# Weights copied once to bf16 in DRAM, and later weight loads moved from the GpSimd queue to the SyncE queue

## The chip, the cores and the metric

The kernel runs on all 8 cores of one Trainium2 chip. Every core runs the same program on its own slice of the input and nothing is exchanged between cores. The metric is the device time in microseconds of the slowest core; several runs are taken and their median is given. A profile of one execution on the slowest core (core 4) belongs to the kernel.

Engines in the text: TensorE (PE in rows; PEld is its weight loading), VectorE (DVE), ScalarE (ACT), GpSimd (POOL) and SyncE (SP). Two of them issue the DMAs of this kernel: GpSimd's go to the queue that the profile calls software_dynamic (q0), SyncE's to hardware_dynamic (q1).

## The reference

One layer of a hybrid decoder on x of shape (2, 8192, 1024), float32. Each sub-layer is wrapped in RMSNorm before and after:

```python
x = x + 0.5 * rms_norm(swiglu(rms_norm(x, ffn1_pre_g), ffn1_w_gu, ffn1_w_down), ffn1_post_g)
y = hybrid_mixer(rms_norm(x, mix_pre_g), w_in, ...)      # RG-LRU channels || sliding-window attention, then w_o
x = x + rms_norm(y, mix_post_g)
x = x + 0.5 * rms_norm(swiglu(rms_norm(x, ffn2_pre_g), ffn2_w_gu, ffn2_w_down), ffn2_post_g)
```

`swiglu` multiplies by a 1024 x 5632 matrix (gate and up) and by a 2816 x 1024 matrix (down). The RG-LRU is a recurrence over the sequence, so a core that owns a later part of the sequence has to compute FFN 1 and the recurrence of the tokens before it as well. All weights come in as float32; the matmuls take bf16.

## The kernel before, in words

**Tiles.** Each core works on 16 tiles of 512 tokens. Twelve tiles (`npre`) are only there to bring the recurrence's state up to date: FFN 1 and the LRU part of the mixer (4 of the 14 blocks of `win`). The last four (`o0` to `o3`) are the core's own: whole mixer, FFN 2, and the store. Activations lie transposed in SBUF, 128 channels by 512 tokens.

**Weights.** No weight stays in SBUF. Every use is loaded anew into a ring of 5 slots by `wload` (line 250, the DMA at line 252), a DMA issued by GpSimd that reads float32 in DRAM and writes bf16 in SBUF. An FFN on one tile takes 22 loads of `wgu` (step j: 8 matmuls for the gate, 8 for up) and then 8 loads of `wd` (step m: 22 matmuls). A load waits until TensorE has finished with the block that lay in its slot, that is the fifth load before it. In all there are 440 loads of `wgu`, 160 of `wd`, 106 of `win` and 32 of `wo`.

**x and the output.** SyncE issues only the loads of x (line 558; four blocks b of 128 tokens a tile into two staging buffers `xst`, then TensorE transposes of line 566, seen in the rows at line 116) and the stores of the output (line 594; TensorE transposes, two ACT copies into `xst` at line 590, then the DMA). The x load of block b = 2 waits for the transposes of block 0, since they share a buffer. A store waits for the ACT copies, and those for the transposes.

**What sets the order.** `Sched.add` appends every operation to one list. `emit` (lines 72 to 141) splits the list by engine and keeps its order on each: an engine, and so its DMA queue, carries out its operations strictly in the order in which they were added, and a wait of one holds back all that follow on that engine. The list is made by generators that `interleave` merges (lines 654 to 658): after each step of the main generator (an FFN, one step being one `wgu` or `wd` block), one step of the side generator (`ratio` 2: two steps) is taken. For the first 12 tiles the main is FFN 1 of tile t, and the side is the residual of tile t-1, the x loads and the norm of tile t+1, and then the LRU of tile t-1 (lines 675 to 682). For the own tiles the combinations are written out by hand (lines 683 to 694). The stores of `o0`, `o1` and `o2` (`ST`) are the side of an FFN: one store block after each step (lines 688, 689 and 692); the first two are followed by the x loads of a later tile. The stores of `o3` stand alone at the end.

Waits on DMAs go by one semaphore for each ring slot; `op.sigval` is the count at which an operation is done.

Of the kernel before, what the change touches and what calls it, by code (L numbers as in the profile page):

```python
# [8 lines left out]
BF16 = mybir.dt.bfloat16  # L9
# [5 lines left out]
NJ = DFF // 128  # L15
# [4 lines left out]
EPS = 1e-6  # L20
NSLOT = 5
PIPELINE = True
SLOT_ELEMS = 2816

V_F1PRE, V_F1POST, V_MIXPRE, V_MIXPOST, V_F2PRE, V_F2POST = 0, 8, 16, 24, 32, 40
# [8 lines left out]
class Sched:  # L34

    def __init__(self):
        self.ops = []
        self.lastw = {}
        self.readers = {}

    def add(self, eng, fn, reads=(), writes=(), stream=None):
        op = Op()
# [29 lines left out]
    def emit(self, nc, stack, final_streams):  # L72
        engs = ["pe", "act", "dve", "pool", "sp"]
        esem = {e: stack.enter_context(nc.semaphore("sem_" + e)) for e in engs}
        ssem = {}
        cnt = {e: 0 for e in engs}
        scnt = {}
        for op in self.ops:
            if op.stream is not None:
                if op.stream not in ssem:  # L80
                    ssem[op.stream] = stack.enter_context(nc.semaphore("st_" + op.stream))
                    scnt[op.stream] = 0
                scnt[op.stream] += 16
                op.sigval = scnt[op.stream]
            elif op.sig:
                cnt[op.eng] += 1
                op.sigval = cnt[op.eng]
        waited = {e: {} for e in engs}
        per = {e: [] for e in engs}
        for op in self.ops:  # L90
            w = waited[op.eng]
            need = {}
            for y in op.deps:
                s = ssem[y.stream] if y.stream is not None else esem[y.eng]
                key = id(s)
                if y.sigval > w.get(key, 0) and y.sigval > need.get(key, (None, 0))[1]:
                    need[key] = (s, y.sigval)
            for key, (s, v) in need.items():
                w[key] = v
                op.waits.append((s, v))  # L100
            per[op.eng].append(op)
        block = stack.enter_context(nc.Block())

        self.pe_tags = []

        class _Cnt:
            def __init__(self, e):
                self.e, self.n = e, 0

            def matmul(self, *a, **k):  # L110
                self.n += 1
                return self.e.matmul(*a, **k)  # L112

            def transpose(self, *a, **k):
                self.n += 1
                return self.e.transpose(*a, **k)  # L116

        def run(e, name):
            ce = _Cnt(e) if name == "pe" else e
            for op in per[name]:  # L120
                for (s, v) in op.waits:
                    e.wait_ge(s, v)
                if name == "pe":
                    n0 = ce.n
                ins = op.fn(ce)
                if name == "pe":
                    self.pe_tags.append((op.tag, n0, ce.n))
                if op.stream is not None:
                    ins.then_inc(ssem[op.stream], 16)
                elif op.sig:  # L130
                    ins.then_inc(esem[name], 1)
            if name == "sp":
                for st in final_streams:
                    if st in ssem:
                        e.wait_ge(ssem[st], scnt[st])

        block.tensor(lambda e: run(e, "pe"))
        block.scalar(lambda e: run(e, "act"))
        block.vector(lambda e: run(e, "dve"))
        block.gpsimd(lambda e: run(e, "pool"))  # L140
        block.sync(lambda e: run(e, "sp"))


def build_program(npre=12, nown=NOWN, stop_after="all"):
    ntiles = npre + nown
    nc = bass.Bass("TRN2", target_bir_lowering=False)
# [4 lines left out]
    win = dt_in("win", [14, 128, 1024])  # L151
# [3 lines left out]
    masks_d = dt_in("masks", [128, 3 * 128])  # L155
    ident_d = dt_in("ident", [128, 128])
    out = nc.dram_tensor("out", [nown * NT, D], F32, kind="ExternalOutput").ap()

    S = Sched()
    stack = contextlib.ExitStack()  # L160
    with stack:
# [85 lines left out]
        S.add("act", lambda e: e.activation(out=esink[:], in_=vec[:, V_SINK:V_SINK + 4], func=AF.Exp),  # L247
              reads=["vec"], writes=["esink"])

        def wload(src_ap, nel):  # L250
            slot = nxt("slot", NSLOT)
            S.add("pool", lambda e: e.dma_start(out=ring[slot][:, 0:nel], in_=src_ap, max_dma_last_dim=4096),  # L252
                  writes=[("ring", slot)], stream="ring%d" % slot)
            return slot

        def sumsq_squares(src_fn, src_keys, nchunks):
            sis = []
# [71 lines left out]
        def gen_ffn_main(which, par):  # L329
            hn = hnf[par]  # L330
            hk = [("hnf", par, k) for k in range(8)]
            for j in range(NJ):
                slot = wload(wgu[which][j], 2048)
                bg = nb()
                bu = nb()

                def mm(e, slot=slot, bk=bg, off=0):
                    for k in range(8):
                        ins = e.matmul(ps[bk][:], lhsT=ring[slot][:, k * 256 + off:k * 256 + off + 128], rhs=hn[:, k, :],
                                       start=(k == 0), stop=(k == 7))  # L340
                    return ins
                S.add("pe", mm, reads=[("ring", slot)] + hk, writes=[("ps", bg)])
                S.add("pe", lambda e, mm=mm, slot=slot, bu=bu: mm(e, slot, bu, 128), reads=[("ring", slot)] + hk,
                      writes=[("ps", bu)])
                gi = nxt("sg", 2)
                S.add("act", lambda e, bg=bg, gi=gi: e.activation(out=sg[gi][:], in_=ps[bg][:], func=AF.Sigmoid),  # L346
                      reads=[("ps", bg)], writes=[("sg", gi)])
                S.add("dve", lambda e, bg=bg, gi=gi: e.tensor_tensor(out=sg[gi][:], in0=ps[bg][:], in1=sg[gi][:],  # L348
                                                                    op=ALU.mult),
                      reads=[("ps", bg), ("sg", gi)], writes=[("sg", gi)])  # L350
                S.add("dve", lambda e, bu=bu, gi=gi, j=j: e.tensor_tensor(out=act[:, j, :], in0=ps[bu][:], in1=sg[gi][:],  # L351
                                                                         op=ALU.mult),
                      reads=[("ps", bu), ("sg", gi)], writes=[("act", j)])
                yield

            def down(m):
                slot = wload(wd[which][m], 2816)
                bk = nb()

                def mm(e, lo=0, hi=NJ):  # L360
                    for kk in range(lo, hi):
                        ins = e.matmul(ps[bk][:], lhsT=ring[slot][:, kk * 128:(kk + 1) * 128], rhs=act[:, kk, :],
                                       start=(kk == 0), stop=(kk == NJ - 1))
                    return ins
                sp = NJ - 4
                S.add("pe", lambda e: mm(e, 0, sp), reads=[("ring", slot)] + [("act", kk) for kk in range(sp)],
                      writes=[("ps", bk)])
                S.add("pe", lambda e: mm(e, sp, NJ), reads=[("ring", slot)] + [("act", kk) for kk in range(sp, NJ)],
                      writes=[("ps", bk)])
                return bk  # L370
            yield from gen_outproj(down, y, "y", SSB1)

        def proj_chunk(n):
            slot = wload(win[n], 1024)
            bk = nb()

            def mm(e):
                for k in range(8):
                    ins = e.matmul(ps[bk][:], lhsT=ring[slot][:, k * 128:(k + 1) * 128], rhs=hnm[:, k, :],
                                   start=(k == 0), stop=(k == 7))  # L380
                return ins
            S.add("pe", mm, reads=[("ring", slot)] + [("hnm", k) for k in range(8)], writes=[("ps", bk)])
            return bk
# [65 lines left out]
        def gen_kv_proj():  # L449
# [2 lines left out]
            S.add("act", lambda e: e.activation(out=kT[:, 128:128 + NT], in_=ps[bk][:], func=AF.Copy),  # L452
                  reads=[("ps", bk)], writes=["kT"])
            yield
            slot = wload(win[13], 1024)
            bv = nb()

            def mm(e):
# [67 lines left out]
        def gen_mixer_tail(par):  # L526
# [10 lines left out]
                yield  # L537

            def oproj(m):
                slot = wload(wo[m], 1024)  # L540
                bk = nb()

                def mm(e):
                    for kk in range(8):
                        ins = e.matmul(ps[bk][:], lhsT=ring[slot][:, kk * 128:(kk + 1) * 128], rhs=hnm[:, kk, :],
                                       start=(kk == 0), stop=(kk == 7))
                    return ins
                S.add("pe", mm, reads=[("ring", slot)] + [("hnm", k) for k in range(8)], writes=[("ps", bk)])
                return bk
# [121 lines left out]
        else:  # L671
            A1 = lambda t: gen_ffn_main(0, t % 2)
            ST = lambda t: gen_store_x(t - npre, t % 2)
            run(gen_A0(0))
            for t in range(npre):
                side = []
                if t >= 1:
                    side.append(gen_Bhead(t - 1))
# [116 lines left out]
```

## Time and profile before

| what | value |
|---|---|
| median of 3 runs | 3502.29 us (3494.32 to 3798.65) |
| the profiled execution, its own time | 3493.6 us |
| its span on core 4, first to last instruction | 3492.1 us |
| spans of the eight cores | 3474.2 to 3492.1 us |
| mean granted TensorE clock of the cores | 0.931 to 0.937 |
| TensorE busy | 2951.4 us (85%) |
| ScalarE, VectorE, GpSimd busy | 46%, 44%, 15% |
| DMA bytes landed, mean over the span | 427.31 MB, 122 GB/s |

The profiled execution's own time is 1.5 us above its span: that is what lies around the span. It is 8.7 us (0.25%) under the median. A busy share is over the whole span; matmuls are pipelined, so busy time is not time at peak. A DMA's MB is what it writes: a `wgu` load of 1 MB of float32 counts as 512 KB.

### The profile page before, as it was taken

Reading aid. Unit: us, or ns where it says so; the run is one execution under the profiler, and the core shown is the slowest. Engines: PE = TensorE matmul, PEld = TensorE weight load, DVE = VectorE, ACT = ScalarE, POOL = GpSimd, SP = SyncE. Lnnn points to the kernel's source line nnn. Section 1 sums busy time; section 2 is a strip of 40 time slices with the busy share of each in tenths; the row PEclk is TensorE's granted clock in tenths of the full one; section 3 lists DMA queues with packets and bytes.
Section 4 is the critical chain, followed back from the end, with each engine's and each line's share of the span. In section 5 each row is a group of like instructions: output and inputs, shape, how many; then the busy total and the mean of one; then the engine's idle time right before and its main releaser. Section 6 shows DMA issues by size and latency. Waiting matters only on the chain.

```text
span 3492.1 us, 41016 instructions; the slowest of 8 cores (3474.2 to 3492.1 us)
## 1 busy us (share of the span) xinstructions
PE 2951.4 (85%) x12994; PEld 1317.8 (38%) x13256; DVE 1546.7 (44%) x2378; ACT 1614.2 (46%) x2384; POOL 507.0 (15%) x744
## 2 busy tenths in 40 slices
PE   6999999989999889999999867766797985875787
PEld 3444443434444344443444322322343432332333
DVE  3264544655445454554545353443332244254252
ACT  3255454554544545545554464364322255345322
POOL 1111111111111111111111111110111110110110
PEclk9999999999999999999999988887899997987999
DMA  8998989889798898978978654653787964663676
GB/s 151 148 153 126 150 134 137 147 126 155 129 142 138 133 150 131 144 132 134 151 125 134 100 93 64 95 96 55 129 147 146 143 108 65 92 97 58 92 135 111
DMA packets 236335, 427.31 MB, mean 122 GB/s; under 512 B 13280, under 2 KB 95456, under 8 KB 236128
## 3 DMA queue, kind: packets, MB, share of 16 engines
q0 software_dynamic: 224320, 382.61, 73.2%
q1 hardware_dynamic: 11808, 42.07, 3.6%
q8 instruction: 114, 1.87, 0.2%
q14 instruction: 93, 0.76, 0.1%
HBM read 798.81 MB, written 8.39 MB: 231 GB/s over the span
## 4 chain that ended last, share of the span: by engine, by line
PE 60%; DVE 16%; ACT 15%; issue 6%; DMA 3%; DVEq 0%; ACTq 0%; SPq 0%; another core or an unknown queue 0%; POOLq 0%
PE ps L112 58%; DVE s_xc L404 2%; DVE s_y L319 2%; DMA s_xst<-xs 2%; ACT s_sq L261 2%; DVE s_sg L348 2%; PE ps L116 2%; DVE s_act L351 2%; DVE s_hnm L288 2%; DVE s_dn L520 2%; ACT L346 1%; ACT L426 1%; DVE s_hseq L439 1%; ACT s_sg L346 1%; ACT L276 1%
## 5 line engine op out<-in xcount | busy, mean ns | idle before, releaser
L112 PE MATMUL ps<-s_hnf,s_ring 128*128 128x512 bf16 x6889 | 1637.6, 393 | 153.4 <-DVE s_ycat L521 62.1
L112 PEld LDWEIGHTS ps<-s_hnf,s_ring 128*128 128x128 bf16 x7040 | 704.3, 101 | 1036.4 <-issue 291.2
L112 PE MATMUL ps<-s_act,s_ring 128*128 128x512 bf16 x3452 | 790.4, 382 | 41.0 <-DVE s_act L351 34.7
L348 DVE TENSOR_TENSOR s_sg<-ps,s_sg 128x512 f32<-128x512 f32 x440 | 303.2, 689 | 1015.6 <-ACT s_sg L346 907.2
L252 POOL DMA_DIRECT2D s_ring<-wgu x440 | 309.7, 704 | 1663.2 <-PE ps L112 1423.8
L112 PEld LDWEIGHTS ps<-s_act,s_ring 128*128 128x128 bf16 x3520 | 345.5, 98 | 462.6 <-issue 57.3
L346 ACT ACTIVATE s_sg<-ps 128x512 f32<-128x512 f32 x440 | 259.7, 594 | 267.5 <-PE ps L112 250.2
L351 DVE TENSOR_TENSOR s_act<-ps,s_sg 128x512 bf16<-128x512 f32 x440 | 304.4, 692 | 99.5 <-PE ps L112 67.4
L112 PE MATMUL ps<-s_hnm,s_ring 128*128 128x512 bf16 x1036 | 260.5, 396 | 75.8 <-DVE s_ycat L521 43.1
L299 ACT ACTIVATE s_y<-ps 128x512 f32<-128x512 f32 x160 | 94.9, 593 | 416.1 <-PE ps L112 416.1
L112 PE MATMUL ps<-s_sq,s_ones 128*128 128x512 bf16 x504 | 185.9, 413 | 98.3 <-ACT s_sq L261 59.0
L346 ACT ACT_TABLE_LOAD x139 | 178.3, 1283 | 152.8 <-PE ps L112 150.6
L252 POOL DMA_DIRECT2D s_ring<-wd x160 | 119.3, 745 | 700.0 <-PE ps L112 682.6
L261 ACT ACTIVATE s_sq<-s_xT 128x512 bf16<-128x512 f32 x288 | 162.8, 624 | 78.6 <-DVE s_xT L325 77.5
L407 ACT ACTIVATE s_xcb<-s_xc 128x512 bf16<-128x512 f32 x64 | 40.3, 629 | 334.3 <-DVE s_xc L404 334.3
L112 PEld LDWEIGHTS ps<-s_hnm,s_ring 128*128 128x128 bf16 x1064 | 105.6, 100 | 211.3 <-issue 96.2
L404 DVE SCALAR_TENSOR_TENSOR s_xc<-s_xl,s_vec,s_xc 128x512 f32<-128x512 f32 x192 | 144.2, 751 | 20.7 <-DVE s_xc L400 0.9
L319 DVE SCALAR_TENSOR_TENSOR s_y<-s_y,s_gh,s_rs 128x512 f32<-128x512 f32 x160 | 107.8, 747 | 82.8 <-ACT s_rs L278 82.8
L570 ACT ACTIVATE s_xT<-ps 128x512 f32<-128x512 f32 x128 | 72.9, 596 | 149.2 <-PE ps L116 113.5
L435 DVE TENSOR_TENSOR s_i_t<-s_i_t,s_m_t 128x512 f32<-128x512 f32 x64 | 44.3, 692 | 215.5 <-ACT s_m_t L431 215.5
L288 DVE SCALAR_TENSOR_TENSOR s_hnf<-s_xT,s_vec,s_rs 128x512 bf16<-128x512 f32 x160 | 107.8, 746 | 68.1 <-ACT s_rs L278 68.1
L112 PEld LDWEIGHTS ps<-s_sq,s_ones 128*128 128x128 bf16 x512 | 50.3, 98 | 208.5 <-issue 171.3
(83 smaller groups left out, 1819.7 us busy)
## 6 DMA issues: line engine op xcount, KB each, us to landing
s_ring<-wgu POOLq DMA_DIRECT2D x440, 512.0 KB, 7.6
s_ring<-wd POOLq DMA_DIRECT2D x160, 704.0 KB, 9.6
s_xst<-xs SPq DMA_DIRECT2D x64, 512.0 KB, 7.7
s_ring<-win POOLq DMA_DIRECT2D x106, 256.0 KB, 5.6
s_ring<-wo POOLq DMA_DIRECT2D x32, 256.0 KB, 4.5
out<-s_xst SPq DMA_DIRECT2D x16, 512.0 KB, 8.0
s_wgb<-wg POOLq DMA_DIRECT2D x1, 256.0 KB, 6.7
s_masks<-masks POOLq DMA_DIRECT2D x1, 96.0 KB, 8.9
```

The source lines that it names most:

```text
L112: return self.e.matmul(*a, **k)
L116: return self.e.transpose(*a, **k)
L252: S.add("pool", lambda e: e.dma_start(out=ring[slot][:, 0:nel], in_=src_ap, max_dma_last_dim=4096), writes=[("ring", slot)], stream="ring% ...
L261: S.add("act", lambda e, k=k, si=si: e.activation(out=sq[si][:], in_=src_fn(k), func=AF.Square), reads=[src_keys[k]], writes=[("sq", si)])
L288: S.add("dve", lambda e, k=k: e.scalar_tensor_tensor(out=dst[:, k, :], in0=xt[:, k, :], scalar=vec[:, gcol + k:gcol + k + 1], in1=rs[ri][: ...
L299: S.add("act", lambda e, m=m, bk=bk: e.activation(out=ybuf[:, m, :], in_=ps[bk][:], func=AF.Copy), reads=[("ps", bk)], writes=[(ykey, m)])
L319: S.add("dve", lambda e, k=k: e.scalar_tensor_tensor(out=ybuf[:, k, :], in0=ybuf[:, k, :], scalar=gh[:, ghcol + k:ghcol + k + 1], in1=rs[r ...
L346: S.add("act", lambda e, bg=bg, gi=gi: e.activation(out=sg[gi][:], in_=ps[bg][:], func=AF.Sigmoid), reads=[("ps", bg)], writes=[("sg", gi)])
L348: S.add("dve", lambda e, bg=bg, gi=gi: e.tensor_tensor(out=sg[gi][:], in0=ps[bg][:], in1=sg[gi][:], op=ALU.mult), reads=[("ps", bg), ("sg" ...
L351: S.add("dve", lambda e, bu=bu, gi=gi, j=j: e.tensor_tensor(out=act[:, j, :], in0=ps[bu][:], in1=sg[gi][:], op=ALU.mult), reads=[("ps", bu ...
L404: S.add("dve", lambda e, k=k: e.scalar_tensor_tensor(out=xc[:], in0=xl[:, c, k:k + NT], scalar=cw(k), in1=xc[:], op0=ALU.mult, op1=ALU.add ...
L570: S.add("act", lambda e, bk=bk, half=half, b=b: e.activation(out=xt[:, half * 4:(half + 1) * 4, b * 128:(b + 1) * 128], in_=ps[bk][:].rear ...
```

## The change: what it does

Six DRAM tensors of bf16 are added, one for each weight tensor. `precast` adds, on GpSimd, one DMA for each block that reads the float32 block in DRAM and writes the bf16 block in DRAM; it waits for nothing. The copies of `wgu1`, `wd1` and `win` (22 + 8 + 14 = 44) are added to the list after the x loads and norm of tile 0 and ahead of the first weight load of tile 0; those of `wgu2`, `wd2` and `wo` (22 + 8 + 8 = 38) ahead of the first weight load of tile 2. All copies of a group add to one semaphore, and `emit` gives each of them the group's final count, so whoever reads one block waits for the whole group.

`wload` now takes a name and a block number. For a name in `bf_ok` the load is issued by SyncE, reads the bf16 copy and waits for its group, beside the wait for the slot; otherwise it is GpSimd's DMA as before. From tile 2 on that holds for `wgu1`, `wd1` and `win`, from tile 5 on for the rest. So 30 + 34 = 64 weight loads of tiles 0 and 1 stay where they were and the other 674 move to SyncE's queue, at the place that they have in the list between the x loads and the stores. The arithmetic is unchanged.

```diff
--- before.py
+++ after.py
@@ -20,6 +20,7 @@
 EPS = 1e-6
 NSLOT = 5
 PIPELINE = True
+USE_PRECAST = True
 SLOT_ELEMS = 2816
 
 V_F1PRE, V_F1POST, V_MIXPRE, V_MIXPOST, V_F2PRE, V_F2POST = 0, 8, 16, 24, 32, 40
@@ -37,6 +38,7 @@
         self.ops = []
         self.lastw = {}
         self.readers = {}
+        self.group_streams = set()
 
     def add(self, eng, fn, reads=(), writes=(), stream=None):
         op = Op()
@@ -85,6 +87,9 @@
             elif op.sig:
                 cnt[op.eng] += 1
                 op.sigval = cnt[op.eng]
+        for op in self.ops:
+            if op.stream in self.group_streams:
+                op.sigval = scnt[op.stream]
         waited = {e: {} for e in engs}
         per = {e: [] for e in engs}
         for op in self.ops:
@@ -155,6 +160,11 @@
     masks_d = dt_in("masks", [128, 3 * 128])
     ident_d = dt_in("ident", [128, 128])
     out = nc.dram_tensor("out", [nown * NT, D], F32, kind="ExternalOutput").ap()
+    dt_bf = lambda n, s: nc.dram_tensor(n, s, BF16).ap()
+    wgu_b = [dt_bf("wgu1_bf", [NJ, 128, 2048]), dt_bf("wgu2_bf", [NJ, 128, 2048])]
+    wd_b = [dt_bf("wd1_bf", [8, 128, 2816]), dt_bf("wd2_bf", [8, 128, 2816])]
+    win_b = dt_bf("win_bf", [14, 128, 1024])
+    wo_b = dt_bf("wo_bf", [8, 128, 1024])
 
     S = Sched()
     stack = contextlib.ExitStack()
@@ -247,11 +257,29 @@
         S.add("act", lambda e: e.activation(out=esink[:], in_=vec[:, V_SINK:V_SINK + 4], func=AF.Exp),
               reads=["vec"], writes=["esink"])
 
-        def wload(src_ap, nel):
+        precast_done = set()
+        bf_ok = set()
+
+        def precast(name, src, dst, nblk, group):
+            S.group_streams.add(group)
+            for j in range(nblk):
+                S.add("pool", lambda e, j=j: e.dma_start(out=dst[j], in_=src[j], max_dma_last_dim=4096),
+                      writes=[("wb", name, j)], stream=group)
+            precast_done.add(name)
+
+        def wload(name, j, nel):
+            src32, srcbf = WSRC[name]
             slot = nxt("slot", NSLOT)
-            S.add("pool", lambda e: e.dma_start(out=ring[slot][:, 0:nel], in_=src_ap, max_dma_last_dim=4096),
-                  writes=[("ring", slot)], stream="ring%d" % slot)
+            if USE_PRECAST and name in bf_ok:
+                S.add("sp", lambda e: e.dma_start(out=ring[slot][:, 0:nel], in_=srcbf[j]),
+                      reads=[("wb", name, j)], writes=[("ring", slot)], stream="ringH%d" % slot)
+            else:
+                S.add("pool", lambda e: e.dma_start(out=ring[slot][:, 0:nel], in_=src32[j], max_dma_last_dim=4096),
+                      writes=[("ring", slot)], stream="ringS%d" % slot)
             return slot
+
+        WSRC = {"gu0": (wgu[0], wgu_b[0]), "gu1": (wgu[1], wgu_b[1]), "d0": (wd[0], wd_b[0]), "d1": (wd[1], wd_b[1]),
+                "win": (win, win_b), "wo": (wo, wo_b)}
 
         def sumsq_squares(src_fn, src_keys, nchunks):
             sis = []
@@ -330,7 +358,7 @@
             hn = hnf[par]
             hk = [("hnf", par, k) for k in range(8)]
             for j in range(NJ):
-                slot = wload(wgu[which][j], 2048)
+                slot = wload("gu%d" % which, j, 2048)
                 bg = nb()
                 bu = nb()
 
@@ -354,7 +382,7 @@
                 yield
 
             def down(m):
-                slot = wload(wd[which][m], 2816)
+                slot = wload("d%d" % which, m, 2816)
                 bk = nb()
 
                 def mm(e, lo=0, hi=NJ):
@@ -371,7 +399,7 @@
             yield from gen_outproj(down, y, "y", SSB1)
 
         def proj_chunk(n):
-            slot = wload(win[n], 1024)
+            slot = wload("win", n, 1024)
             bk = nb()
 
             def mm(e):
@@ -452,7 +480,7 @@
             S.add("act", lambda e: e.activation(out=kT[:, 128:128 + NT], in_=ps[bk][:], func=AF.Copy),
                   reads=[("ps", bk)], writes=["kT"])
             yield
-            slot = wload(win[13], 1024)
+            slot = wload("win", 13, 1024)
             bv = nb()
 
             def mm(e):
@@ -537,7 +565,7 @@
                 yield
 
             def oproj(m):
-                slot = wload(wo[m], 1024)
+                slot = wload("wo", m, 1024)
                 bk = nb()
 
                 def mm(e):
@@ -673,6 +701,17 @@
             ST = lambda t: gen_store_x(t - npre, t % 2)
             run(gen_A0(0))
             for t in range(npre):
+                if USE_PRECAST and t == 0:
+                    precast("gu0", wgu[0], wgu_b[0], NJ, "pc_a")
+                    precast("d0", wd[0], wd_b[0], 8, "pc_a")
+                    precast("win", win, win_b, 14, "pc_a")
+                if USE_PRECAST and t == 2:
+                    bf_ok.update(("gu0", "d0", "win"))
+                    precast("gu1", wgu[1], wgu_b[1], NJ, "pc_b")
+                    precast("d1", wd[1], wd_b[1], 8, "pc_b")
+                    precast("wo", wo, wo_b, 8, "pc_b")
+                if USE_PRECAST and t == 5:
+                    bf_ok.update(("gu1", "d1", "wo"))
                 side = []
                 if t >= 1:
                     side.append(gen_Bhead(t - 1))
```

## Rows read from the trace of the kernel before

**Rows 1.** The page's busy times and its DMA queues (MB landed, share of 16 engines).

```profile
PE 2951.4 (85%) x12994; PEld 1317.8 (38%) x13256; DVE 1546.7 (44%) x2378; ACT 1614.2 (46%) x2384; POOL 507.0 (15%) x744
...
q0 software_dynamic: 224320, 382.61, 73.2%
q1 hardware_dynamic: 11808, 42.07, 3.6%
```

**Rows 2.** Waits of TensorE, whole span: us in total, times, longest us.

```profile
PE ps L112 <- DVE s_ycat L521: 114.6, 16, 10.8
...
PE ps L116 <- DMA s_xst<-xs: 47.5, 12, 12.3
...
PE ps L112 <- DMA s_ring<-wgu: 0.3, 1, 0.3
```

**Rows 3.** Timeline of TensorE in a middle tile: start us, busy us, [idle before].

```profile
1199.93 13.97 PE L112 MATMUL ps<-s_hnf,s_ring 128*128 128x512 bf16 x63
...
1224.79 3.62 PE L112 MATMUL ps<-s_hnf,s_ring 128*128 128x512 bf16 x16
...
1234.29 3.62 PE L112 MATMUL ps<-s_hnf,s_ring 128*128 128x512 bf16 x16
```

**Rows 4.** The same view, tile 2's start.

```profile
311.55 13.97 PE L112 MATMUL ps<-s_hnf,s_ring 128*128 128x512 bf16 x62
```

**Rows 5.** Busy us by engine in 50-us stages; last three: clock, DMA share, GB/s.

```profile
100.00:150.00 50.00, 49.74 (x228) 22.63 (x232) 10.72 (x16) 9.33 (x17) 9.11 (x13) 1.00 1.09 157
```

**Rows 6.** Timeline of all engines at the start.

```profile
2.77 3.55 POOL L252 DMA_DIRECT2D s_ring<-wgu  x5
...
38.12 4.00 PE L112 MATMUL ps<-s_hnf,s_ring 128*128 128x512 bf16 x9 [7.15 <-DVE s_hnf L288]
```

**Rows 7.** DMA in the first 40 us: queue, MB, share; issues, KB, median us to landing.

```profile
q1 hardware_dynamic: 1152, 3.27, 25.7%
...
s_ring<-wgu POOLq DMA_DIRECT2D x5, 512.0 KB, 20.0
```

**Rows 8.** The ring loads of line 252: forms and us from issue to landing.

```profile
L252 POOL DMA_DIRECT2D s_ring<-win x106: 531/571/571, 198.3 to 3151.4; - x106
...
DMA to landing us min/median/max: 3.4/7.6/28.0
```

**Rows 9.** Waits of SyncE's queue.

```profile
SPq L122 <- PE ps L116: 1720.2, 58, 132.7
```

**Rows 10.** Timeline of all engines, stores of o0 and x loads of o2.

```profile
2506.68 1.04 PE L116 MATMUL ps<-s_ident,s_xT 128*128 128x128 f32 x8
...
2507.55 3.62 PE L112 MATMUL ps<-s_hnf,s_ring 128*128 128x512 bf16 x15
...
2509.03 13.94 SPq L594 DMA_DIRECT2D out<-s_xst  x4
...
2536.48 1.94 PE L116 MATMUL ps<-s_ident,s_xst 128*128 128x128 f32 x8 [12.33 <-DMA s_xst<-xs]
...
2538.21 5.71 PE L112 MATMUL ps<-s_hnf,s_ring 128*128 128x512 bf16 x16
```

**Rows 11.** The x loads of line 558: ns min/median/max of an issue, us to landing.

```profile
L558 SPq DMA_DIRECT2D s_xst<-xs x64: 327/328/432, 2.0 to 2699.5; - x64
...
DMA to landing us min/median/max: 3.2/7.7/9.7
```

**Rows 12.** Timeline of TensorE in own tiles: matmuls after an idle stretch.

```profile
2081.31 5.30 PE L112 MATMUL ps<-s_hnf,s_ring 128*128 128x512 bf16 x16 [4.07 <-DVE s_sg L348]
...
2233.59 6.09 PE L112 MATMUL ps<-s_hnf,s_ring 128*128 128x512 bf16 x16 [3.99 <-DVE s_hnf L288]
```

**Rows 13.** The same view, x loads of o3.

```profile
2692.13 1.94 PE L116 MATMUL ps<-s_ident,s_xst 128*128 128x128 f32 x8 [11.19 <-DMA s_xst<-xs]
2693.86 4.69 PE L112 MATMUL ps<-s_hnf,s_ring 128*128 128x512 bf16 x16
```

**Rows 14.** Waits of TensorE from 100 to 1900 us.

```profile
PE ps L116 <- DMA s_xst<-xs: 4.1, 4, 1.7
```

## The prediction

> **What bounds the kernel now.** I read the page's busy times first: TensorE is busy for 85% of the span, and the GpSimd queue's packets fill 73.2% of the DMA engines' time [rows 1]. Two resources stand near their limits, so the next view has to say which one waits for the other: the waits of TensorE. There a weight load that comes late costs 0.3 us in the whole span; the long waits are for VectorE's attention work (114.6 us) and for loads of x (47.5 us) [rows 2]. So the ring of five slots hides the weight loads completely, and halving the bytes that they read can give nothing directly. The timeline of a middle tile shows the same from TensorE's side: from one step to the second after it, two steps and two transposes take 9.5 us [rows 3], and four steps without side work take 13.97 us, some 3.45 us each without the last one's drain (3.62 with it). The stages agree: from 100 to 150 us TensorE is busy for 49.74 of 50 us at a granted clock of 1.00, although the DMA engines are full (157 GB/s landed) [rows 5]. It is TensorE and, in the own tiles, VectorE's chains that set the time. What the change can do is shorten the waits for x, or make new waits for weights.
>
> **The copies at the start.** This is the largest term. The 44 copies stand on GpSimd's queue ahead of the first weight load. They write 22 x 0.524 + 8 x 0.721 + 14 x 0.262 = 20.97 MB and read twice that. That the queue serves in order is seen in the five first ring loads: issued within 3.55 us from 2.77 us on [rows 6], they land after 20.0 us in the median [rows 7], the last of all loads after 28.0 us at most, where one alone takes 3.4 us [rows 8]. So the first weight block lands behind all copies. Their rate is shown nowhere; the nearest row is the same cast with the same queue into SBUF. Fastest: 157 GB/s [rows 5], 134 us. Slowest: DRAM now carries the writes too, and if the 62.9 MB that are read and written share the 314 GB/s that the loads read there, 200 us. The ends are not far apart and both are of this queue; I take the middle, 167 us. The x loads of the start take 25.7% of 40 us = 10.3 us of the engines [rows 7]. First weight block: 2.8 + 167 + 10.3 + 3.4 = 183.5 us, against first FFN matmuls at 38.1 us, where they waited for the norm and not for weights [rows 6]. That is **+145 us**, between +102 (134 us, and no loss to x) and +179 (200 us). Nothing covers it: TensorE has no other work before tile 0.
>
> The Trainium skill (HBM Reference, Specifications) gives about 358 GB/s for each core when both cores of a pair stream; an estimate from that page is 176 us for the 62.9 MB, and the sum below would be 9 us higher. No run here shows that limit.
>
> **Tiles 0 and 1** keep their 64 loads on GpSimd. They come at 157 GB/s, one 0.524 MB block in 3.3 us, and a step takes TensorE 3.45 us or more, so I cost them at nothing, although the ring no longer starts full.
>
> **The waits for the groups.** The first reader of a copy is tile 2. Before, the first `win` load (tile 1's side work) was issued at 198.3 us [rows 8] and tile 2 began at 311.55 us [rows 4]; shifted by 145 us, that is far behind the first group's end. The second group has from tile 2 to tile 14. Nothing.
>
> **674 issues on SyncE.** One takes 0.33 us there [rows 11], 222 us in all, spread over some 3100 us in a queue that spent 1720.2 us waiting for transposes alone [rows 9]. Hidden; without that cover it would be 0.33 us in each step of 3.45 us.
>
> **The second group beside the loads.** Its 38 copies (19.4 MB) follow the last load of tile 1. From then on two queues share the engines. By the page a GpSimd packet writes 382.61 MB / 224320 = 1706 B at 382.61 MB / (0.732 x 3492 us) = 150 GB/s, 0.182 us on one of 16 engines; a SyncE packet moves 3563 B at 335 GB/s, 0.170 us [rows 1]. If they take turns, SyncE's queue is left 16 x 3563 B / 0.352 us = 162 GB/s. It needs 22 x 0.524 + 8 x 0.721 + 4 x 0.262 = 18.35 MB of weights and 2.1 MB of x a tile, and a tile takes (1199.93 - 311.55) / 6 = 148 us [rows 3, 4]: 138 GB/s. It fits, barely. With packets of the copies 1.5 times as long (200 / 134) 129 GB/s are left, below the 152 GB/s of an FFN step (0.524 MB in 3.45 us): some 32 us over the 300 us of copying. I take **+8 us**, near the end that the page's packets give; bounds 0 and 32.
>
> That an engine goes round its queues packet by packet is what the Trainium skill says (DMA: Bandwidth & Descriptors, Queues, rings and completion order); no run here shows it alone.
>
> **Loads behind x on SyncE.** The x load of block 2 waits for the transposes of block 0, and the load of step 7 is now queued behind it. Both are issued some 1 us after the transposes that stand ahead of the step at 1224.79 us; the load is needed at the step at 1234.29 us, 9.5 us later [rows 3]. An uncontended 512 KB load on this queue lands in 3.2 us [rows 11], two in under 5. Nothing, except while the second group runs (in the 8 us).
>
> **Loads behind the stores on SyncE.** This is the new wait. A store block waits for ScalarE's copies of transposes that TensorE does only after step j; the load of step j+1 is behind it in the list. Before, step 1 began at 2507.55 us, right on the transposes, and the store was issued at 2509.03 us [rows 10]. Now the load of step 1 is issued at 2509.03 + 0.33 and lands 3.2 us later, or, with the store's 0.524 MB at 335 GB/s ahead of it, 4.8 us later: TensorE stands still for 5.0 to 6.6 us; I take 5.8. Then the clock: after 4.07 and 3.99 us of idling a step took 5.30 and 6.09 us instead of 3.62 [rows 12], so 1.7 to 2.5 us more, 2.1 in the mean. Each store block holds exactly one load, since the next store block follows one step later; three tiles have four interleaved blocks: 12 x 7.9 = **+95 us** (80 to 109). The stores of `o3` have no loads behind them.
>
> **What the x loads give back.** The loads for `o2` and `o3` waited for the last stores to land and then landed slowly: 12.33 and 11.19 us, and the transposes and step after them ran cold (1.94 for 1.04, 5.71 and 4.69 for 3.62) [rows 10, 13]. Now block 0 is issued right behind the load of the step ahead of it, its buffer's store long landed: -15.3 and -13.2. In the first tiles 4.1 us of such waits are left [rows 14]; the start's do not count. Together **-33 us**; at worst nothing.
>
> **The sum.** 3493.6 (the profiled execution) + 145 + 95 - 33 + 8 = 3709 us. That execution is 9 us under the median of the runs shown; 9 added, **3718 us**, 6.2% over 3502. All low ends: 3493.6 + 102 + 80 - 33 + 9 = 3652; all high ends 3493.6 + 179 + 109 + 32 + 9 = 3823.
>
> **The rivals** (all with the 9 us).
> *The copies are slower still.* If a packet from DRAM to DRAM took the engine twice its time, the group needs 267 us: +100 at the start, +7 beside the loads, 3825 us. For it: no row shows such a transfer. Against it: the copies use the queue, the cast and the size limit of loads whose rate is known.
> *The stores hold nothing.* If the loads behind them came early enough, 3718 - 95 = 3623 us. For it: the store stands only 1.5 us behind the transposes. Against it: the order of the list.
> *Not slower: a queue lets later DMAs overtake.* If a ring load need not wait for the bytes of the copies ahead of it, the start costs nothing, and a load behind a store lands in 3.2 us: 3493.6 + 80 - 33 + 8 + 9 = 3558 us, +1.6%. It decides where the start costs under about 15 us. Against it stand the 20.0 us of [rows 7].
> *The new queue simply serves better.* Nothing waits for SyncE's order, the copies hide, only the waits for x go: 3493.6 - 33 + 9 = 3470 us, -0.9%. Against it: the 33 us are all there is to win. The Trainium skill (DMA: Bandwidth & Descriptors, Issuing engine by pattern) names SyncE for simple loads and calls its path generally faster; the packets agree (335 against 150 GB/s), TensorE's waits do not need it.
>
> **How the numbers follow.** Forecast 0.72; slower copies 0.10; stores hold nothing 0.09; overtaking 0.06; better queue 0.03. 2% is about what a measurement of this kernel can tell from no change. Slower by more: 0.72 + 0.10 + 0.09, less a little for low ends together, 0.90. Within: the last two, 0.09. Faster: 0.01, since no row has 70 us to win. The range 3620 to 3820 holds forecast and silent stores, and leaves out 0.19.
>
> **What would show it.** Right: the first FFN matmul at 160 to 215 us, its releaser a ring DMA; twelve waits of TensorE of 5 to 7 us for the ring, each after a store's transposes; no 11 to 12 us wait for `xst`; middle tiles still of 148 us. Wrong: ring loads that land among the copies; waits for the ring in every tile; or a first group done far outside 134 to 200 us.

## The result, and the profile after

The changed kernel takes 3798.75 us (median of 10 runs, 3792.64 to 4063.26) against 3495.33 us before (10 runs of the same series): ratio 1.0868, 95% interval 1.0847 to 1.0889. The two medians are over all ten runs, while the ratio and its interval leave out runs in which the cores of a die ran at a lower granted clock; where an experiment below had only one undisturbed execution, the profiled one, its time is the one given. The profiled execution after took 3792.6 us, its span on core 7 is 3791.1 us: 299.0 us more than before.

The page's busy times and queues, to be laid beside [rows 1]:

```profile
PE 2993.6 (79%) x13256; PEld 1322.0 (35%) x13256; DVE 1540.3 (41%) x2378; ACT 1614.3 (43%) x2384; POOL 90.9 (2%) x152
...
q1 hardware_dynamic: 108864, 388.67, 32.3%
q0 software_dynamic: 42304, 76.39, 16.3%
```

TensorE has the same work (262 of its matmuls are missing from the trace of before); SyncE's queue now moves 388.67 MB in 32.3% of the engines' time, where GpSimd's needed 73.2% for about as much. With the copies, the two queues together fill 48.6% instead of 76.8%, and the kernel is slower. The waits of TensorE say where (us in total, times, longest), beside [rows 2]:

```profile
PE ps L117 <- DMA s_ring<-wgu: 183.0, 1, 183.0
PE ps L117 <- DVE s_ycat L549: 114.2, 16, 10.8
PE ps L117 <- DMA s_ring<-wgu_bf: 110.8, 23, 8.4
...
PE ps L121 <- DMA s_xst<-xs: 27.8, 6, 12.5
```

VectorE's wait is the same as before. New are one wait of 183.0 us and 23 waits for bf16 blocks, together 110.8 us; the waits for x fell from 47.5 to 27.8 us, and all of those lie in the start and in tile 0.

**Where the 299 us lie**, by the same landmarks in both timelines: first FFN matmul 38.1 to 222.4 us, +184.3; from there to the start of tile 2, +1.1; tiles 2 and 3, +52.9; tile 4 to the first FFN 2 step of o1, -16.4; the three stretches with interleaved stores +18.6, +22.8 and +36.6 (the first two have x loads behind the stores, the third has none); the rest -0.9. Each trace is read on its slowest core, core 4 before and core 7 after. For the -16.4 that matters: core 7 takes 1876.7 us for that stretch before and 1876.5 after, and the median of the eight cores goes from 1883.1 to 1877.0, so what the change gives there is some 6 us.

The start, timeline of TensorE (beside [rows 6]), and the DMA from 40 to 200 us:

```profile
35.29 4.11 PE L117 MATMUL ps<-s_sq,s_ones 128*128 128x512 bf16 x8 [1.46 <-ACT s_sq L289]
222.44 6.51 PE L117 MATMUL ps<-s_hnf,s_ring 128*128 128x512 bf16 x16 [183.04 <-DMA s_ring<-wgu]
```

```profile
q0 software_dynamic: 8921, 17.14, 100.9%
```

The first weight block was behind 20.97 MB of copies, which the queue wrote at 17.14 MB in 160 us, 107 GB/s. From 0 to 222 us, when the first block was in, the same queue wrote:

```profile
q0 software_dynamic: 12147, 23.11, 95.7%
```

Less the copies and 0.36 MB of constants, at least 1.8 of the 2.62 MB of the first five weight blocks had been written by then: they land together and not one after the other.

Tiles 2 to 4, timeline of TensorE: the row that opens the tile, beside [rows 4]. Tile 2 takes 182.7 us, tile 3 167.4, against 148 before (the view ends at 860 us, within the last row's group):

```profile
496.98 13.97 PE L117 MATMUL ps<-s_hnf,s_ring 128*128 128x512 bf16 x64
...
679.71 13.97 PE L117 MATMUL ps<-s_hnf,s_ring 128*128 128x512 bf16 x64
...
847.11 13.11 PE L117 MATMUL ps<-s_hnf,s_ring 128*128 128x512 bf16 x60
```

The queues while the second group runs (500 to 700 us), and after it (900 to 1200 us): MB, share of 16 engines, and median us from issue to landing:

```profile
q0 software_dynamic: 7087, 13.73, 59.8%
q1 hardware_dynamic: 6077, 22.67, 40.2%
...
s_ring<-wgu_bf SPq DMA_DIRECT2D x24, 512.0 KB, 20.4
```

```profile
q1 hardware_dynamic: 11254, 41.76, 42.1%
...
s_ring<-wgu_bf SPq DMA_DIRECT2D x45, 512.0 KB, 3.7
```

A bf16 block lands after 3.7 us when SyncE's queue is alone, and after 20.4 us beside the copies. Five steps with their side work take 5 x 4.75 us [rows 3], and that is as far as the ring of five reaches: half of the blocks take longer than 20.4 us, and eleven come too late for their step.

One of the twelve store blocks, timeline of all engines, beside [rows 10]:

```profile
2741.44 1.04 PE L121 MATMUL ps<-s_ident,s_xT 128*128 128x128 f32 x8
...
2742.62 1.09 ACT L618 ACTIVATE s_xst<-ps 128x512 f32<-128x512 f32 x2 [2.84 <-PE ps L121]
2743.79 0.34 SPq L622 DMA_DIRECT2D out<-s_xst  x1
2744.28 0.33 SPq L274 DMA_DIRECT2D s_ring<-wgu_bf  x1
...
2748.38 6.47 PE L117 MATMUL ps<-s_hnf,s_ring 128*128 128x512 bf16 x16 [5.91 <-DMA s_ring<-wgu_bf]
```

The transposes end, ScalarE copies, SyncE issues the store and only then the next weight load, and TensorE's step waits 5.91 us and then runs cold: 6.47 us for 16 matmuls instead of 3.62, at a granted clock of 0.50 (the lower of its two levels, 1.2 GHz) from 2748 to 2751 us. All twelve waits from 2700 us on sum to 79.6 us.

### The profile page after: what moved, and what is told of

The parts are those of the page before. It is cut to its first block, busy times and chain, and to the rows that moved or that the text cites. A ratio compares the mean times of both kernels' runs of the same rounds, so it can differ in the third digit from the quotient of the medians.

```text
span 3791.1 us, 41288 instructions; the slowest of 8 cores (3779.5 to 3791.1 us)
## 1 busy us (share of the span) xinstructions
PE 2993.6 (79%) x13256; PEld 1322.0 (35%) x13256; DVE 1540.3 (41%) x2378; ACT 1614.3 (43%) x2384; POOL 90.9 (2%) x152
## 3 DMA queue, kind: packets, MB, share of 16 engines
q1 hardware_dynamic: 108864, 388.67, 32.3%
## 4 chain that ended last, share of the span: by engine, by line
PE 56%; ACT 14%; DVE 14%; issue 5%; another core or an unknown queue 5%; DMA 5%; DVEq 0%; ACTq 0%; SPq 0%
PE ps L117 55%; DMA s_ring<-wgu_bf 4%; DVE s_y L347 2%; ACT s_sq L289 2%; DVE s_xc L432 2%; PE ps L121 2%; DVE s_hnm L316 1%; DVE s_sg L376 1%; DVE s_dn L548 1%; ACT L374 1%; ACT L454 1%; DVE s_act L379 1%; DVE s_hseq L467 1%; ACT L304 1%
## 5 line engine op out<-in xcount | busy, mean ns | idle before, releaser
L117 PE MATMUL ps<-s_hnf,s_ring 128*128 128x512 bf16 x7040 | 1679.2, 398 | 433.5 <-DMA s_ring<-wgu 183.0
L316 DVE SCALAR_TENSOR_TENSOR s_hnf<-s_xT,s_vec,s_rs 128x512 bf16<-128x512 f32 x160 | 107.8, 746 | 76.8 <-ACT s_rs L306 76.8
L329 ACT ACTIVATE s_sq<-ps 128x512 bf16<-128x512 f32 x192 | 113.6, 592 | 0.0
L461 DVE TENSOR_TENSOR s_i_t<-s_i_t,s_xc 128x512 f32<-128x512 f32 x64 | 44.2, 690 | 170.0 <-ACT s_i_t L451 170.0
```

Source lines behind the costliest of these rows:

```text
L316: S.add("dve", lambda e, k=k: e.scalar_tensor_tensor(out=dst[:, k, :], in0=xt[:, k, :], scalar=vec[:, gcol + k:gcol + k + 1], in1=rs[ri][: ...
L329: S.add("act", lambda e, bk=bk, si=si: e.activation(out=sq[si][:], in_=ps[bk][:], func=AF.Square), reads=[("ps", bk)], writes=[("sq", si)])
```

## The experiments

The theory after the comparison: three costs that have nothing to do with each other. (1) Copies ahead of the first load in one queue. (2) Two queues that share the engines while the second group is written. (3) Loads behind stores in SyncE's order. Each has a rival.

**No second group.**

```diff
-                    precast("gu1", ...); precast("d1", ...); precast("wo", ...)
-                if USE_PRECAST and t == 5:
-                    bf_ok.update(("gu1", "d1", "wo"))
```

> The changed kernel without the second group of copies: FFN 2 and w_o stay float32 on GpSimd's queue. Theory (three separate costs: copies ahead of the first load 184 us, engines shared with the second group 53 us, loads behind stores about 8.6 us each): tiles 2 and 3 fall back from 183 and 167 us to 147 each; of the twelve waits behind stores the eight in FFN 2 vanish (their loads are no longer on SyncE) and the four in FFN 1 of o2 stay; the x wait of o2 (12 us) comes back. 3799 - 53 - 69 + 15 = 3690 us, 3675 to 3715. Rival (tiles 2 and 3 are slow because their loads stand behind x loads on SyncE, whatever else runs): tiles 2 and 3 stay near 183 and 167, 3745 us.

Measured 3680.7 us. Timeline of TensorE, the openings of tiles 2 to 4:

```profile
491.82 13.97 PE L117 MATMUL ps<-s_hnf,s_ring 128*128 128x512 bf16 x64
...
638.46 13.97 PE L117 MATMUL ps<-s_hnf,s_ring 128*128 128x512 bf16 x64
...
785.45 13.97 PE L117 MATMUL ps<-s_hnf,s_ring 128*128 128x512 bf16 x64
```

146.6 and 147.0 us: cost (2) is gone, so x loads on SyncE alone do not slow a tile. Four waits behind stores remain (31.4 us), those of FFN 1, and one x wait of 13.7 us is back. As the theory had it.

**Stores on GpSimd.**

```diff
-                S.add("sp", lambda e, ...: e.dma_start(out=out[r0:r0 + 128, :], in_=xst[xi][:]), ..., stream="xst%d" % xi)
+                S.add("pool", lambda e, ...: e.dma_start(out=out[r0:r0 + 128, :], in_=xst[xi][:]), ..., stream="ost%d" % xi)
```

> The changed kernel with the output stores issued by GpSimd, which is idle by then, instead of SyncE; all weight loads stay on SyncE. Theory (order on SyncE: a load stands behind a store that waits for ScalarE): all twelve waits for the ring in the own tiles vanish, and with them the cold steps after them: about 104 us, 3799 - 104 = 3695 us, 3680 to 3710; the x loads of o2 and o3 may wait a few us again. Rival (a load that shares the engines with a store lands late, or the ring is too short for this queue): waits of 3 to 6 us remain behind each store, 3740 to 3790 us.

Measured 3701.5 us, 97 less. Waits of TensorE from 2600 us to the end:

```profile
PE ps L121 <- DMA s_xst<-xs: 3.7, 2, 2.0
...
PE ps L117 <- DMA s_ring<-wgu_bf: 0.6, 1, 0.6
```

0.6 us are left of 79.6, with the stores on the same engines at the same time: it was the order on SyncE, not the traffic.

**Second group spread** over tiles 2 to 6, each copy held until a step of FFN 1 is done.

```diff
-                    precast("gu1", ...); precast("d1", ...); precast("wo", ...)
+                if todo_b and j % 3 == 0:        # in gen_ffn_main, after the step's last VectorE operation
+                    S.add("pool", <copy of todo_b.pop(0)>, reads=[("act", j)], stream="pc_b")
```

> The changed kernel with the same 38 copies of the second group spread over tiles 2 to 6, one after every third step of FFN 1 instead of all at once. Theory (two queues that both have work leave SyncE's queue too little; a copy now and then is covered by the ring of five): the 53 us shrink to 0 to 15, 3799 - 45 = 3754 us, 3745 to 3765, tiles 2 to 6 at 147 to 150 us. Rival (each copied byte costs its time wherever it stands): tiles 2 to 6 at 157 us each, 3799 us unchanged.

Measured 3740.9 us, 4 us below the range. Openings of tiles 2 and 5 in the timeline of TensorE, 440.3 us apart, 146.8 a tile, and the landing of a bf16 block from 500 to 700 us:

```profile
495.32 13.97 PE L117 MATMUL ps<-s_hnf,s_ring 128*128 128x512 bf16 x64
...
935.66 13.97 PE L117 MATMUL ps<-s_hnf,s_ring 128*128 128x512 bf16 x64
```

```profile
s_ring<-wgu_bf SPq DMA_DIRECT2D x31, 512.0 KB, 6.5
```

6.5 us are well inside the ring. The same bytes cost nothing when they come one block at a time.

**Larger packets in the copies.**

```diff
-    e.dma_start(out=dst[j], in_=src[j], max_dma_last_dim=4096)
+    e.dma_start(out=dst[j], in_=src[j], max_dma_last_dim=16384)
```

> The changed kernel with the copies cut into pieces of up to 16 KB of float32 instead of 4 KB. Theory A (the copies are held by bytes through the engines or DRAM): the rate stays at 108 GB/s written, the first FFN matmul stays at 220 us (215 to 225), 3799 us. Theory B (held by a fixed cost of each packet): pieces twice as long at least take less, rate 140 to 160 GB/s, first matmul at 160 to 180 us, 3745 us. Larger packets of the second group may hold SyncE's queue longer: then tiles 2 and 3 become slower, by up to 40 us more.

Measured 3873.2 us. The first matmul, the DMA from 500 to 700 us, the queues alone from 500 to 650 us, and the openings of tiles 2 and 3:

```profile
214.23 4.00 PE L117 MATMUL ps<-s_hnf,s_ring 128*128 128x512 bf16 x9 [167.77 <-DMA s_ring<-wgu]
```

```profile
q0 software_dynamic: 2813, 16.20, 66.4%
q1 hardware_dynamic: 4019, 13.77, 28.8%
...
s_ring<-wgu_bf SPq DMA_DIRECT2D x15, 512.0 KB, 35.6
```

```profile
q0 software_dynamic: 2341, 13.69, 74.8%
q1 hardware_dynamic: 2341, 7.91, 24.6%
```

```profile
486.40 3.61 PE L117 MATMUL ps<-s_hnf,s_ring 128*128 128x512 bf16 x15
...
760.03 13.97 PE L117 MATMUL ps<-s_hnf,s_ring 128*128 128x512 bf16 x63
```

The start gained 8 us: packets are not what holds the copies. Beside the loads they are decisive. A copy's packet is now 16.20 MB / 2813 = 5.8 KB instead of 1.9, the landing of a bf16 block 35.6 us instead of 20.4, and tile 2 lasts from 486 to 760 us, 274 instead of 183; tile 3 is free of copies and takes 20 us less. My upper figure for both was 40 us more; it is some 70. From 500 to 650 us, where both queues have work throughout, each moves 2341 packets: they take turns, one packet of the one and one of the other.

**The two mended edits together** (second group spread, stores on GpSimd; the diffs above).

> Second group paced and the stores on GpSimd, both of the edits that were tried alone. Theory (independent costs): 3741 - 97 = 3644 us, 3630 to 3660; what is left over 3496 is the wait for the first weight block (about 180) less some 30 for x and the middle tiles. Rival (the two edits meet: with stores on GpSimd the second group was already in the same place): nothing beyond the better of the two, 3700 us.

Measured 3643.5 us: the 58 us of the one and the 97 us of the other add up (3798.75 - 58 - 97 = 3644).

**Only gate and up copied.**

```diff
-                    precast("d0", ...); precast("win", ...)      # and no second group
```

> Only the 22 gate/up blocks of FFN 1 are copied ahead of tile 0 (11.53 MB written instead of 20.97); everything else stays float32 on GpSimd's queue, and there is no second group. Theory (one queue in order at 107.5 MB/ms): the first FFN matmul moves from 222 to 222 - 9.44/0.1075 = 134 us, 3680 - 88 = 3592 us against the kernel without the second group, 3580 to 3610. Rival (a fixed cost of having copies at all, such as the first write to DRAM or the queue's set-up): first matmul stays above 190 us, 3650 us or more.

```profile
130.32 6.08 PE L117 MATMUL ps<-s_hnf,s_ring 128*128 128x512 bf16 x16 [92.12 <-DMA s_ring<-wgu]
```

The start goes with the megabytes ahead of it. The total is 3609 us, 17 more than the 3592 forecast. The 17 show on cores 4 to 7 alone (spans of 3597 to 3608 us against 3580 to 3591): on core 4 tile 2 lasts 163 us, at a granted clock of 0.86 from 400 to 570 us against 0.98 on core 0, with no new wait.

**A copy without a cast.** 44 bf16 to bf16 copies added behind the first group on the kernel with both edits.

```diff
+    S.add("pool", lambda e, ...: e.dma_start(out=dst[jb], in_=src[jb], max_dma_last_dim=2048),
+          reads=[("wb", name, jb)], ..., stream="pc_c")
```

> The kernel with both groups mended, plus 44 copies that nobody uses, bf16 to bf16 from DRAM to DRAM, in packets of the same written size, on GpSimd's queue behind the first group and ahead of the first weight load. It measures the rate of a copy without cast: 20.97 MB written, as much read. Theory A (bytes read and written share some 320 MB/ms, as with the cast: 107 written and 214 read): 131 us, first FFN matmul at 354 us. Theory B (each written packet costs its time, cast or not): 195 us, 418 us. Theory C (the cast alone is slow, a plain copy runs as fast as a plain load, 335 MB/ms): 63 us, 286 us.

The first matmul, and the DMA from 230 to 340 us, where only these copies run:

```profile
355.55 6.04 PE L117 MATMUL ps<-s_hnf,s_ring 128*128 128x512 bf16 x16 [317.00 <-DMA s_ring<-wgu]
```

```profile
q0 software_dynamic: 5114, 17.54, 95.6%
```

17.54 MB in 110 us, 159 GB/s written and as much read, 318 together; with the cast 107 and 214, 321 together. The first matmul is within 2 us of theory A's. Packets were not held equal, though: 17.54 MB / 5114 is 3.4 KB, not the 1.9 of the casting copies, so theory B, counted in packets of 16 x 160 us x 1.009 / 8921 = 0.29 us, would give about 111 us here and not 195. What rules B out is the run with larger packets, which wrote 107 GB/s from 40 to 200 us in packets of 5.8 KB too.

**Both groups spread.** The first group too, one copy behind every third load on GpSimd's queue in tiles 0 to 5.

```diff
+                if todo_a and j % 3 == 0:
+                    S.add("pool", <copy of todo_a.pop(0)>, writes=[("wb", name, jb)], stream="pc_a")
```

> As the paced kernel with stores on GpSimd, but the first group is spread as well: one copy behind every third step's load on GpSimd's queue in tiles 0 to 5, which stay float32. Theory (a copy takes the engines some 4.9 us wherever it stands, and loads of float32 leave them nearly no room): first FFN matmul at 38 us, tiles 0 to 5 take 155 to 165 us instead of 148, so 60 to 100 us of the 184 stay: 3520 to 3565 us. Rival (only the place counted, the engines have room): tiles 0 to 5 at 148 us, 3460 to 3480 us.

Measured 3571.4 us, 6 us above the range; tiles 1 to 4 take 158, 165, 176 and 161 us (openings of tiles 1 to 3, then the DMA from 200 to 500 us):

```profile
196.88 13.97 PE L117 MATMUL ps<-s_hnf,s_ring 128*128 128x512 bf16 x64
...
355.15 13.97 PE L117 MATMUL ps<-s_hnf,s_ring 128*128 128x512 bf16 x64
...
520.53 13.97 PE L117 MATMUL ps<-s_hnf,s_ring 128*128 128x512 bf16 x64
```

```profile
q0 software_dynamic: 24117, 41.94, 101.2%
```

The engines are full (101.2%), as they nearly were before (87 to 89% in tiles 2 to 4): spreading helps only where there is room.

**Blocks kept from the ring.** No copy from DRAM to DRAM: SyncE writes a block back as bf16 after GpSimd has loaded it.

```diff
+                if name not in ("gu0", "d0") or tile_no[0] >= 3 or j % 4 == tile_no[0]:
+                    S.add("sp", lambda e: e.dma_start(out=srcbf[j], in_=ring[slot][:, 0:nel]),
+                          reads=[("ring", slot)], writes=[("wb", name, j)], stream="keep%d" % slot)
+                    bf_ok.add((name, j))
```

> No copies from DRAM to DRAM: SyncE writes a block from the ring to DRAM after GpSimd has loaded it as before, a quarter of the FFN 1 blocks in each of tiles 0 to 3, the others at their first load; later loads of the block are bf16 on SyncE; stores on GpSimd. Theory (the change's three costs are the place of the copies, their cast at 107 GB/s, and the stores on SyncE; what bf16 loads give back is some 15 us in the middle tiles and some 28 us at the x loads of o2 and o3): first FFN matmul at 38 us again, tiles 0 to 3 within 5 us of before, total 3455 to 3475 us, ratio to before 0.988 to 0.995. Rival (bf16 loads give nothing that the extra writes do not take): 3490 to 3520 us, ratio 0.998 to 1.007.

Measured 3504.2 us, ratio 1.0027 (1.0000 to 1.0055): the rival was right. The start is mended (first matmul 39.4 us), tiles 4 to 11 give back 12 us and the x loads 15, less than expected, and tiles 0 to 3 lose some 13 us, the tiles where FFN 2 and `w_o` are first used some 20, the last stores 4. Of the 12 us, too, part is the choice of core: by the median of the cores, tiles 4 to 11 go from 1181.1 to 1174.3 us.

**Kept later.** The write two loads after the load; tiles 1 to 4; last stores on SyncE.

```diff
+            while keep and nload[0] - keep[0][0] >= 2:
+                <write keep.pop(0) to DRAM on SyncE>
```

> As the kernel that keeps blocks from the ring (ratio 1.0027), but a block is written to DRAM only two loads after its own load, so that SyncE need not wait for the load to land; FFN 1 blocks in tiles 1 to 4 instead of 0 to 3; the last tile's stores back on SyncE. That kernel lost 15 us in tiles 0 to 3, some 20 us in FFN 2 of o0 where all first loads are kept, 4 us at the last stores, and won 9 us in tiles 4 to 11 and 17 us at the x loads of o2 and o3. Theory (the losses are SyncE's waits behind the writes, and the full engines of tile 0): 3470 to 3485 us, ratio 0.994 to 0.998. Rival (the losses are the engines' time for the writes): 3495 to 3505, ratio 1.000 to 1.004.

Measured 3485.1 us, ratio 0.9992 (0.9982 to 1.0003). Between the two theories. SyncE's waits may have been some of the loss, but three things were changed at once, and no run separates them.

**Kept later, FFN 1 and `w_in` only.** The same with one condition less, stores of o1 alone on GpSimd.

```diff
-    name in ("gu1", "d1", "wo") or (name == "win" and t >= 1) or ...
+    (name == "win" and t >= 1) or ...
```

> The same, but only FFN 1 and w_in are kept; FFN 2 and w_o stay float32 on GpSimd in every use, the stores of o0, o2 and o3 stay on SyncE, those of o1 go to GpSimd. Theory: nothing is lost in FFN 2 of o0, the x wait of o2 (12 us) stays as before, that of o3 goes: 3465 to 3480 us, ratio 0.992 to 0.997. Rival (bf16 loads give nothing): 3490 to 3500, ratio 0.999 to 1.002.

Measured 3476.5 us against 3488.1, ratio 0.9965 (0.9950 to 0.9980): faster than both kernels, by a third of a per cent, and within the theory's range. In the timeline of TensorE the openings of tiles 6 and 11 are 732.5 us apart, 146.5 a tile (core 7; before, tiles 4 to 11 take 146.8 on core 7 and 148.5 on core 4):

```profile
909.11 13.97 PE L117 MATMUL ps<-s_hnf,s_ring 128*128 128x512 bf16 x64
```

```profile
1641.60 13.97 PE L117 MATMUL ps<-s_hnf,s_ring 128*128 128x512 bf16 x64
```

## Why the prediction was right, and where its sizes were not

The sign, the causes and their places held: one wait at the start, twelve behind the stores, nothing in the middle tiles. 3798.75 us lies inside the stated range; the forecast value was 81 us short, and two terms of the sum make that up (39 and 45 us). That the total stayed in the range owes something to luck: both terms passed their own high ends, by 26 us together, and there was room because the range's upper end had counted the 33 us of the x waits at nothing, while they did come back.

- **The copies at the start**: +184 us, not 145, 5 us above my own high end (+179). The queue's order was right: the first block came after all copies, and with 9.44 MB less it came 92 us earlier. The term that was mis-sized is the rate: I took the middle between 134 and 200 us, and the copies took about 195 (20.97 MB at 107 GB/s). That is 28 of the 39 us. Of the other 11, some 9 (an estimate) lie behind the copies: the sum gave the first block 3.4 us there, as if it landed alone, but 1.8 MB of the five blocks had landed by then, 12 us at 150 GB/s [rows 1]. The first matmul at 222.4 us also lies outside the 160 to 215 that I had named as a sign of being right. The slow end was not an end but the rule: what is read and written counts together, 318 to 321 GB/s in two kinds of copies between two places in DRAM, as against 314 read by the ring loads [rows 5]. The middle of two bounds stood for a mechanism that I had already named. The Trainium skill (HBM Reference, Specifications) has about 358 GB/s a core with both cores of a pair streaming; by 62.9 MB an estimate from it was 176 us; the trace has 195, so the copies stayed a tenth below that figure. Whether DRAM or the DMA engines set the 320 was not tried.
- **The second group beside the loads**: +53, not 8, and above my high end of 32. It is the same rate again: from 500 to 700 us the copies write 69 GB/s and read twice that, SyncE's loads read 113, 319 GB/s together. I let a copy's packet take 0.182 us, as into SBUF; from 500 to 700 us it took 0.598 x 200 us x 16 / 7087 = 0.270, and a SyncE packet 0.402 x 200 us x 16 / 6077 = 0.212. By the same turns that leaves 16 x 3730 B / 0.482 us = 124 GB/s for a queue that needs 138; it got 22.67 MB / 200 us = 113. So the case that I had put at the edge, packets 1.5 times as long, was the case. What the edge missed besides is the clock: 32 us of waits for the ring, and the rest is mainly steps after them at a lower granted clock (5.3 to 6.3 us instead of 3.62; after a wait of 3.01 us the clock is 0.50 from 530 to 533 us).
- That packets of the two queues take turns is shown by larger packets: 2341 of each queue from 500 to 650 us, although those of the copies were 5.8 KB and SyncE's 3.4, and a landing of 35.6 us instead of 20.4. The Trainium skill (DMA: Bandwidth & Descriptors, Queues, rings and completion order) states that an engine goes round its queues packet by packet, and the trace agrees.
- **Loads behind the stores**: 12 waits of 6.6 us in the mean (5.8 forecast), and a step of 5.7 us in the mean after them, 2.1 over 3.62, as forecast: 104 us instead of 95. The longest are each tile's fourth (7.5 to 8.4 us), where further weight loads, and in two tiles x loads, are issued right behind; that sharing the engines with them is the reason was not tried.
- **What the x loads give back**: the two waits of 12.3 and 11.2 us went, as forecast. The stretch from tile 4 to the first FFN 2 step of o1, which the sum had at nothing, gave some 6 us more by the median of the cores.
- Nothing else moved: 674 issues on SyncE, the group waits, and tiles 0 and 1 cost 1 us together.
- Of the rivals, slower copies came nearest: not twice the packet's time, but 1.5 times. Silent stores are refuted by the store experiment, overtaking in a queue by the gate-and-up experiment.

Left open: in the kernel that keeps blocks from the ring, how its loss in FFN 2 of o0 divides between the engines' time and SyncE's order.

## What to carry to other kernels

Before moving bytes off a queue, look whether the consumer waits for them: here waits for weights cost 0.3 us of 3492, and every queue that the loads were moved past, or made to share, was a new wait. In these runs a DMA queue was an in-order program: what was queued ahead of a load, a copy of megabytes or a store that waits for compute, was on that load's path. Cost a copy from DRAM to DRAM by all bytes that it reads and writes, take the slow end when the mechanism says so, and check that what shares the engines leaves the ring's landing time well inside its depth.

## What the runs showed of the hardware

- Copies from DRAM to DRAM on all eight cores: 107 GB/s written with the cast (321 read and written), 159 without (318). Packets of 5.8 KB instead of 1.9 leave the 107 as they are.
- The packet size of a competing queue moves the other queue's landing time: 3.7 us alone, 20.4 beside packets of 1.9 KB, 35.6 beside 5.8 KB. With the large ones, while both had work, the queues moved exactly as many packets each (2341).
- SyncE's queue, nearly nine tenths of it plain bf16 loads, runs at 388.67 MB / (0.323 x 3791 us) = 317 GB/s of engine time, the casting load at 150 [rows 1].
